# Modulation strips as per-partition columns, the scale multiplied in behind the transposition, four ada buffers

## What was changed

The two halves of the scale, and those of the shift, are no longer spread over all partitions. VectorE copies a strip's four groups of partial sums from PSUM to SBUF, and `mod_columns` makes of each 128 of its columns a column per partition: a matmul with the strip as the stationary side and the two columns `C_BOTH` as the moving side, which sum the four partial sums of the sample (one column) and of the prompt (the other). `norm_g` and `b_ada` come in as 24 rows of 128 and are transposed once. The rows of `x` are multiplied by the inverse root alone, transposed, and then multiplied by the scale column (`full_part`) from PSUM into the buffer of `x`, from which the high and low parts are made. In the sample's tile the shift is added there too, and `sample_row` for scale and shift is gone. `w_ada` has four buffers for its first eight loads, `x` has five, `w_v` four. The order of the issues on SyncE, and of the work on TensorE, ScalarE and VectorE, is changed as shown; `strips` 2 and 3 stand one tile later.

```diff
+    c[p % 32 == 0, C_BOTH] = 1.0
+    c[p % 32 == 1, C_BOTH + 1] = 1.0
...
+        ada += [st.put(f"ada{b}", [P, 4, 512]) for b in range(2, 4)]
+        x_in.append(st.put("x_in4", [P, D]))
+        mod = st.put("mod", [P, D])
         c_silu = st.put("c_silu", [P, KD, 32])
+        mod_rows = st.put("mod_rows", [24, P])
+        strip_rows = [Plan(at).put(f"strip_rows{n}", [P, 512]) for n, at in enumerate((hb_at + 8192, ring_at))]
+        mod_cols = st.put("mod_cols", [P, 24])
+        s_col = st.put("s_col", [P, KD, 2])
+        shift_col = st.put("shift_col", [P, KD, 2])
...
+        ADA_BUF = (0, 1, 2, 3, 0, 1, 2, 3, 2, 3, 2, 3)
...
+        def hf(i):
+            rows = TILES[TILE_ORDER[i]][1]
+            return x_in[i % 5][:, 0:KD * rows].rearrange("p (k t) -> p k t", t=rows)
...
+                if n >= 4:
+                    sp.wait_ge(strip_half, n - 3 if n < 8 else n - 1)
+                sp.dma_start(ada[ADA_BUF[n]][:], wv[:, 4 * r:4 * r + 4, 512 * j:512 * j + 512]).then_inc(
+                    ada_loaded[ADA_BUF[n]], 16)
...
+                if i >= 5:
+                    sp.wait_ge(h_ready, i - 4)
+                sp.dma_start(x_in[i % 5][0:rows, :], a["x_rows"][c0:c0 + rows, :]).then_inc(x_loaded[i % 5], 16)
...
             ada_load(0)
             ada_load(1)
+            sp.dma_start(consts[:, 0:C_EARLY], a["const"][:, 0:C_EARLY]).then_inc(const_loaded, 16)
+            sp.dma_start(mod_rows[0:8, :], a["norm_g"][0:1, :].rearrange("o (k p) -> (o k) p", p=P)).then_inc(cols_loaded, 16)
+            sp.dma_start(mod_rows[8:24, :], a["b_ada"][0:1, 0:2 * D].rearrange("o (k p) -> (o k) p", p=P)).then_inc(
+                cols_loaded, 16)
+            x_load(0)
+            ada_load(2)
+            ada_load(3)
+            wv_load(0)
+            wv_load(1)
+            x_load(1)
+            wv_load(2)
+            wv_load(3)
             sp.wait_ge(zeroed, 2)
-            sp.dma_start(mod[0:2, :], a["b_ada"]).then_inc(mod_loaded, 16)
-            sp.dma_start(consts[:, 0:C_EARLY], a["const"][:, 0:C_EARLY]).then_inc(const_loaded, 16)
-            raw_load(0)
-            raw_load(1)
-            ada_load(2)
-            sp.dma_start(g_bc[:], a["norm_g"]).then_inc(mod_loaded, 16)
-            x_load(0)
-            ada_load(3)
-            raw_load(2)
-            raw_load(3)
-            for i in range(1, 6):
+            sp.dma_start(mod[0:2, :], a["b_ada"][:, 2 * D:3 * D]).then_inc(mod_loaded, 16)
+            for i in range(2, 5):
                 x_load(i)
-            for what, n in ((ada_load, 4), (ada_load, 5), (x_load, 6), (x_load, 7), (ada_load, 6), (ada_load, 7), (x_load, 8),
-                            (x_load, 9), (ada_load, 8), (ada_load, 9), (x_load, 10), (ada_load, 10), (ada_load, 11)):
+            for what, n in ((ada_load, 4), (ada_load, 5), (x_load, 5), (ada_load, 6), (ada_load, 7), (x_load, 6), (x_load, 7),
+                            (ada_load, 8), (ada_load, 9), (x_load, 8), (ada_load, 10), (x_load, 9), (ada_load, 11), (x_load, 10)):
...
+                if j < 4:
+                    pe.wait_ge(strip_copied, j + 1)
+                else:
+                    pe.wait_ge(part_ready, j - 3)
                 for r in range(2):
                     n = 2 * j + r
-                    pe.wait_ge(ada_loaded[n % 2], 16 * (n // 2 + 1))
+                    ada_ready(pe, n)
                     for c in range(4):
-                        m = pe.matmul(psum[32 * c:32 * c + 32, b, :], c_silu[:, 4 * r + c, :], ada[n % 2][:, c, :],
-                                      start=(r == 0), stop=(r == 1))
+                        m = pe.matmul(psum[32 * c:32 * c + 32, 7 if j < 4 else 6, :], c_silu[:, 4 * r + c, :],
+                                      ada[ADA_BUF[n]][:, c, :], start=(r == 0), stop=(r == 1))
                     m.then_inc(strip_half, 1)
+            def mod_columns(j):
...
+                pe.wait_ge(strip_copied, j + 2)
+                for c in range(4):
+                    at = 2 * (4 * j + c)
+                    m = pe.matmul(psum[:, 6, at:at + 2], strip_rows[j // 3][:, P * c:P * c + P], consts[:, C_BOTH:C_BOTH + 2],
+                                  start=True, stop=True)
+                m.then_inc(mod_mm, 1)
...
+                pe.wait_ge(x_scaled, i + 1)
                 if i >= 2:
-                    pe.wait_ge(h_ready, i - 1)
+                    pe.wait_ge(hf_ready, i - 1)
                 dst = turned(i, rows)
                 for k in range(KD):
-                    m = pe.transpose(dst[:, k, :], x_in[i % 4][0:rows, k * P:k * P + P], ident[0:rows, 0:rows])
+                    m = pe.transpose(dst[:, k, :], x_in[i % 5][0:rows, k * P:k * P + P], ident[0:rows, 0:rows])
                 m.then_inc(xt_done, 1)
...
-                if i == 0:
-                    split_done(pe, 1)
-                    split_done(pe, 3)
                 hi, lo = h_cols(1, c0, c0 + rows), h_cols(0, c0, c0 + rows)
                 for k in range(KD):
+                    if i == 0 and k == 4:
+                        x_turn(1)
+                    if i == 0 and k % 2 == 0:
+                        split_done(pe, k // 2)
...
+            pe.wait_ge(cols_loaded, 32)
+            pe.transpose(psum[:, 7, 0:24], mod_rows[:], ident[0:24, 0:24]).then_inc(cols_turned, 1)
+            x_turn(0)
             pe.wait_ge(c_ready, 1)
             strips(0)
-            pe.wait_ge(const_loaded, 16)
-            spread(0)
+            mod_columns(0)
             strips(1)
-            spread(1)
-            x_turn(0)
-            x_turn(1)
+            mod_columns(1)
             for i in range(11):
                 values(i)
                 if i + 2 < 11:
                     x_turn(i + 2)
-                if i in (1, 3, 6, 8):
-                    strips({1: 2, 3: 3, 6: 4, 8: 5}[i])
-                if i == 4:
-                    pe.wait_ge(part_ready, 4)
-                    for j in range(4):
-                        sample_row(j, j, 68 if j < 2 else 4)
+                if i in (2, 4, 6, 8):
+                    strips(1 + i // 2)
+                if i in (3, 5):
+                    mod_columns((1 + i) // 2)
                 if i in (7, 9):
...
+                act.wait_ge(hf_ready, i + 1)
+                if i == 5:
+                    act.wait_ge(mod_mm, 3)
+                nc.scalar.copy(h_cols(1, c0, c0 + rows), hf(i)).then_inc(hi_ready, 1)
...
-            raw_high(0)
-            raw_high(1)
             square(0)
-            raw_high(2)
-            raw_high(3)
-            square(1)
             for i in range(11):
                 high_part(i)
-                for m in {0: (2,), 1: (3, 4), 2: (5, 6)}.get(i, (i + 4,)):
-                    if m < 11:
-                        square(m)
+                if i == 0:
+                    raw_high(0)
+                    raw_high(1)
+                    square(1)
+                    raw_high(2)
+                if i == 1:
+                    raw_high(3)
+                    square(2)
+                    square(3)
+                elif 4 <= i + 2 < 11:
+                    square(i + 2)
                 if i:
...
+            def copy_strips(j):
+                dve.wait_ge(strip_half, 2 * j + 2)
+                if j:
+                    dve.wait_ge(mod_mm, j)
+                dve.tensor_copy(strip_rows[j // 3][:], bank(7)).then_inc(strip_copied, 1)
...
+            def scale_columns():
+                dve.wait_ge(mod_mm, 2)
+                link(dve.tensor_tensor(s_col[:], pairs(0), both(16), ALU.add))
+                link(dve.scalar_tensor_tensor(s_col[:], s_col[:], 1.0, both(0), ALU.add, ALU.mult))
+            def shift_columns():
+                dve.wait_ge(mod_mm, 4)
+                dve.tensor_tensor(shift_col[:], pairs(16), both(8), ALU.add).then_inc(part_ready, 1)
+                dve.wait_ge(part_ready, 1)
...
+                x = x_in[i % 5][0:rows, :]
+                dve.tensor_scalar(x, x, small[0:rows, 48 + i:49 + i], None, ALU.mult).then_inc(x_scaled, 1)
+            def full_part(i):
                 rows = TILES[TILE_ORDER[i]][1]
-                scale = g_bc if i == SAMPLE_AT else s_bc
-                x = x_in[i % 4][0:rows, c]
-                return dve.scalar_tensor_tensor(x, x, small[0:rows, 48 + i:49 + i], scale[0:rows, c], ALU.mult, ALU.mult)
-            def x_norm(i):
-                root_inverse(i)
-                if i == SAMPLE_AT:
-                    dve.wait_ge(row_copied, 4)
-                times_scale(i).then_inc(x_scaled, 1)
+                dve.wait_ge(xt_done, i + 1)
+                x, h = turned(i, rows), hf(i)
+                scale = lambda n, cols: s_col[:, :, n:n + 1].broadcast_to([P, KD, cols])
+                if i != SAMPLE_AT:
+                    dve.tensor_tensor(h, x, scale(1, rows), ALU.mult).then_inc(hf_ready, 1)
+                    return
+                dve.tensor_tensor(h[:, :, 4:rows], x[:, :, 4:rows], scale(1, rows - 4), ALU.mult)
```

(165 more changed lines are left out.)

25 lines of the change are left out of this document (4 added, 21 removed).

## The program it belongs to

```python
mod = jnp.einsum("nd,de->ne", jax.nn.silu(c), w_ada) + b_ada          # w_ada: 1024 x 3072
shift, scale, gate = jnp.split(mod[:, None, :], 3, axis=-1)
h = _rmsnorm(x, norm_g) * (1.0 + scale) + shift                       # x: rows x 1024
z = jnp.einsum("nld,de->nle", h, w_in)                                # split into q, k, v, gates, ...
...                                                                   # four branches
y = jnp.concatenate([b * silu(gp) for b, gp in zip(branches, gate_paths)], axis=-1)
x = x + gate * jnp.einsum("nle,ed->nld", y, w_out);  y = _rmsnorm(x, final_g)
```

## The kernel as it stood

| | before |
|---|---|
| median of 3 runs, us | 412.6 (403.64 to 416.97) |
| profiled execution: its time, us | 403.64 |
| its span on the slowest core, us | 401.8 |
| mean granted TensorE clock, 8 cores | 0.926 to 0.951 |
| TensorE busy | 353.0 us, 88% |
| VectorE / ScalarE / GpSimd busy | 182.6 / 141.1 / 93.9 us |
| TensorE's share of the chain that ended last | 77% |
| TensorE busy, 0 to 20, 20 to 30, 30 to 40 us | 3.87, 5.69, 5.83 us |
| TensorE busy, 40 to 60, 60 to 80, 80 to 100 us | 19.34, 20.00, 20.00 us |
| moved by DMA in the same six stretches | 244, 266, 156, 268, 267, 147 GB/s |

### Its profile

One profiled execution on the slowest core, in us unless ns is written; L12 is line 12 of the kernel. 1 busy time (PEld: TensorE's weight loads), 2 busy tenths in 40 slices (PEclk: granted clock), 3 DMA queues, 4 the chain that ended last, 5 costly groups with the idle time before them and its releaser, 6 DMA issues.

```text
span 401.8 us, 5849 instructions; the slowest of 8 cores (394.2 to 401.8 us)
## 1 busy us (share of the span) xinstructions
PE 353.0 (88%) x2372; PEld 295.0 (73%) x2372; DVE 182.6 (45%) x324; ACT 141.1 (35%) x249; POOL 93.9 (23%) x66
## 2 busy tenths in 40 slices
PE   1155999999999999999895999989999798899993
PEld 0003988677679789999895889779888687677682
DVE  2135644623311412223468544563455677771434
ACT  1225643241220313032341163133466557640132
POOL 0004001010010200070697000100209657760000
PEclk9999999999999999999997999988999899757999
DMA  7994897808930241159535944741011221500002
GB/s 205 283 267 153 253 285 247 278 32 275 326 110 26 77 166 54 52 136 334 164 104 68 170 147 151 60 150 54 2 54 53 77 83 54 210 2 0 0 2 104
DMA packets 18371, 52.91 MB, mean 132 GB/s; under 512 B 2711, under 2 KB 3000, under 8 KB 18214
## 3 DMA queue, kind: packets, MB, share of 16 engines
q1 hardware_dynamic: 15544, 43.88, 36.7%
q0 software_dynamic: 2800, 8.65, 7.3%
HBM read 47.97 MB, written 4.57 MB: 131 GB/s over the span
## 4 chain that ended last, share of the span: by engine, by line
PE 77%; DMA 8%; DVE 7%; ACT 3%; issue 3%; SPq 0%; DVEq 0%; ACTq 0%
PE psum L658 17%; PE psum L659 16%; PE psum L660 16%; DMA ada<-w_ada 6%; PE psum L803 5%; PE psum L842 5%; PE psum L817 4%; PE psum L675 3%; PE psum L704 2%; DMA w_raw<-w_tiles 2%; DVE w_lo L1275 2%; PE psum L691 1%; DVE z_u L1373 1%; DVE lg L1444 1%; ACT w_hi L1019 1%
## 5 line engine op out<-in xcount | busy, mean ns | idle before, releaser
L658 PE MATMUL psum<-h_hi_b,w_hi 128*128 128x260 f32 (+3 forms) x288 | 87.8, 305 | 7.6 <-ACT gates L1060 5.7
L659 PE MATMUL psum<-h_lo_b,w_hi 128*128 128x260 f32 (+3 forms) x288 | 86.7, 301 | 0.0
L660 PE MATMUL psum<-h_hi_b,w_lo 128*128 128x260 f32 (+3 forms) x288 | 86.4, 300 | 0.0
L658 PEld LDWEIGHTS psum<-h_hi_b,w_hi 128*128 128x128 f32 x288 | 56.5, 196 | 10.5 <-ACT gates L1060 6.3
L659 PEld LDWEIGHTS psum<-h_lo_b,w_hi 128*128 128x128 f32 x288 | 56.6, 197 | 0.0
L660 PEld LDWEIGHTS psum<-h_hi_b,w_lo 128*128 128x128 f32 x288 | 56.6, 197 | 0.0
L1275 DVE TENSOR_TENSOR w_lo<-w_raw,w_hi 128x1024 fp32r<-128x1024 f32 x26 | 34.3, 1324 | 43.9 <-ACT w_hi L1019 43.8
L1019 ACT CAST w_hi<-w_raw 128x1024 fp32r<-128x1024 f32 x26 | 27.1, 1048 | 31.1 <-DMA w_raw<-w_tiles 14.1
L650 POOL TENSOR_SCALAR w_raw<-w_raw,y_t 128x1024 f32<-128x1024 f32 x8 | 24.4, 3050 | 27.8 <-DVE wo L1285 27.8
L675 PE MATMUL psum<-ada,c_silu 128*32 128x512 f32 x96 | 15.4, 752 | 10.2 <-DMA ada<-w_ada 10.2
L571 POOL DMA_DIRECT2D v_dram<-v_stage x11 | 6.2, 566 | 77.5 <-ACT v_stage L1029 77.5
(11 more groups left out here) (237 smaller groups left out, 671.6 us busy)
## 6 DMA issues: line engine op xcount, KB each, us to landing
w_raw<-w_tiles SPq DMA_DIRECT2D x26, 512.0 KB, 4.5
ada<-w_ada SPq DMA_DIRECT2D x12, 1024.0 KB, 9.6
x_in<-x_rows SPq DMA_DIRECT2D x10, 512.0 KB, 7.8
w_raw<-w_out SPq DMA_DIRECT2D x9, 512.0 KB, 3.3
w_raw<-w_v SPq DMA_DIRECT2D x4, 512.0 KB, 11.2
consts<-const SPq DMA_DIRECT2D x1, 1947.0 KB, 12.9
v<-v_dram POOLq DMA_DIRECT2D x4, 384.0 KB, 8.1
v<-v_dram POOLq DMA_DIRECT2D x1, 1536.0 KB, 13.4
```

The costliest lines, as they stand in the source:

```text
L658: pe.matmul(out, hi, mhi, start=start, stop=False)
L659: pe.matmul(out, hi, mlo, start=False, stop=False)
L660: return pe.matmul(out, lo, mhi, start=False, stop=stop)
```

## Expected

TensorE, nearly always busy from the first value matmul, was taken as the bound. The earlier start gained about nothing; minus 2.6 us net in the stream took 403.6 to 401. Forecast 401.5 us, range 393 to 411.

## On the chip

The edit cost 4.0% of the run time.

The kernel after took 423.3 us (median of 12 runs, 419.18 to 427.35), the kernel before 412.6 us (median of 13 runs that spread from 403.64 to 425.23). Some runs of before and of later kernels were disturbed ones (the cores of one die at a lower clock), the profiled one of the kernel with x load 9 alone ahead among them, and the ratios leave them out. The ratio of after to before is 1.0396, 95% interval 1.0339 to 1.0453: 4% slower, which sets it against some 407 us of before and not 412.6. The profiled execution took 423.19 us, its span on the slowest core is 421.4 us; the other cores stand between 411.1 and 419.9, where those of before stood between 394.2 and 401.8.

A forecast was written before the change was run, and what follows sets the result against it.

The forecast's parts named there:

- Ninth x load stands behind an ada load that waits for a strip: SyncE's queue, values stage: strongest way to slower; with the added VectorE and ScalarE passes, stalls at every tile give 413 us.
- With four buffers that wait goes: Chain before the first value matmul: the 14.97 us wait for the second pair of ada loads disappears.
- the first value matmul at 35 us: Start of TensorE's value matmuls: summed from x landing, scaling, transposition, strips and w_v parts; about 35 us, 5.5 earlier.
- Most of that is given back inside the first tile: First tile's last quarter waits for w_v's fourth part until 45.7 us; ends about 47.7 against 47.95, so start gains about nothing.
- 2.6 us net from the sample rows less the column matmuls: TensorE's stream: sample rows of 3.53 us go, eight two-column matmuls come at most 0.25 us each, rather 0.11.
- One more VectorE pass per tile as a threat to every tile: Values stage: one more VectorE and ScalarE pass per tile in the chain; with the late ninth x load, 413 us.

## Looking back

### Why the prediction was wrong

It forecast little change (401.5 us, range 393 to 411, 9% for slower by over 2%); the kernel took 423.3 us, 4% slower (ratio 1.0396). The main cause is one load in the wrong place of a queue that issues in program order. The load of x for tile 9 (counted from 0) was put behind a `w_ada` load that waits for the fifth modulation strip. It was issued at 92.60 us, landed at 104.30, and TensorE stood idle; before, it had been issued by 66 us, where such loads took 5.7 to 8.5 us to land, so that it was there over 20 us ahead of the transposition of its tile at 96.6 us. With the x loads moved ahead of such `w_ada` loads, and nothing else changed, the kernel took 409.7 instead of 423.3 us (ratio to before 1.0031); with only that one load moved, 411.2 (1.0114).

Step by step:

- *"Ninth x load stands behind an ada load that waits for a strip": named, and left out of the sum.* The prediction saw the order and made it the way to slower, priced, together with slower tiles, at 413 us. This is the step that failed: it wasn't a risk but certain from the program order, and it could have been worked out. The load could not be issued before the fifth strip, which the order on TensorE puts behind tile 6, and it was needed one tile (5.7 us) and half a strip (1 us) later, where loads of x took 7.8 us to land in the page of before and the square, the root and the scaling behind it take 2.5. From these an estimate of the wait is about 4 us. It was 7.3, as the load took not 7.8 but 11.7 us, with two `w_ada` loads, another x load and two weight loads issued within 4 us of it.
- *What such a late load costs* is more than its wait. From the slowest core before to the slowest core after, the time between the transpositions of tiles 8 and 10 grew by 12.4 us. The wait itself is 7.3. VectorE works in order and stood before the rows of tile 9, so the scaled copy and the low part of tile 8, whose transposition was long done, came late as well: 1.1 us more of waiting. And the clock: with TensorE idle the granted clock of 100 to 110 us is 0.68 (before 1.00), a mix of 1.2 and 2.4 GHz, and value matmuls took 0.43 us apart instead of 0.23, until 113.8. That makes another 3.2 on this tile's transposition, the spread behind it and tile 8's matmuls; the rest, 0.8, is a wait for tile 7's low part behind the strip. The Trainium skill says, in "Perfetto Trace Analysis", section "Tensor Engine Instruction (MATMUL, LD_WEIGHTS)", that VectorE and ScalarE keep strict order, while TensorE may pull weight loads ahead; the trace agrees: VectorE idled 12.15 us before the inverse root of tile 9 with tile 8's work behind it.
- *"With four buffers that wait goes", and the first value matmul at 35 us: right for the time (median of the cores 35.2), wrong for the gain.* It was set against 40.73 us, the page's core before. That core was the last of eight to start; their median is 37.7, so the gain was 2.5 us and not 5.5. That the time itself fits is in part luck, as two terms of its sum erred in opposite ways: on the slowest core after (36.05 us) the first rows of x landed 1.1 us earlier than the sum needs (15.7 and not 16.8), and the two strips with their copies and column matmuls took 9.2 and not 7 us. The gain was no more since the first strip stood behind the transposition of x, which waits for that load. With the x loads ahead, the cast of `w_v`'s last part forward on ScalarE (the two repairs) and the strip put ahead of it as well, the first value matmul starts at 30.6 us and not at 34.1, and the time was 402.0 us after 405.7 (ratios to before 0.9906 and 0.9966, with intervals that just overlap).
- *"Most of that is given back inside the first tile": right in its mechanism, but it is more than a give-back.* The last quarter of the first tile waits for a part of `w_v` whose cast stands behind tile 1's on ScalarE. The prediction had 45.7 us for its arrival, 47.8 was measured on the slowest core, and the next transposition, put at the end of 47.7, ended at 51.8. Of the missing 4 us, 1.0 is the later start, 1.1 the transposition at the low clock (1.72 and not 1; the granted clock of 40 to 50 us is 0.67) with the hand-overs, and 2.0 the low clock behind the wait (0.32 us per value matmul instead of 0.18, and 1.9 us for the transposition). Against the median core of before, the first tile is done 4.9 us later. With that cast moved forward alone the kernel took 419.45 instead of 423.3 us, and the first tile was done 3.6 us earlier.
- *2.6 us net from the sample rows less the column matmuls: about right.* With both repairs the stage from the first to the last tile takes 69.3 us, before 72.4. The eight two-column matmuls of this stage took 0.95 us per four, 1.9 in all (0.9 had been put at the likelier price); the four row matmuls that went had taken 3.5.
- *One more VectorE pass per tile as a threat to every tile: not so.* With the pass made twice in ten tiles, on top of both repairs, the kernel took 4.8 us more, of 12.2 us of added work, and 1.9 of them were there by the end of the first tile.

So the new form of the computation is not slower. With the two orders repaired (the x loads ahead, and the `w_v` cast forward) it takes 405.7 us, a ratio to before of 0.9966 (0.9931 to 1.0000), and with the strip ahead as well 402.0, 0.9906 (0.9865 to 0.9946). The change as made lost 13.6 us by the order of SyncE's issues and 3.9 by that of ScalarE's casts, each repaired alone, and 17.6 came back with both.

On DMA engines and waits the Trainium skill, in "DMA: Bandwidth & Descriptors", section "Anatomy of one DMA — SWDGE (gpsimd) path", says that they do not wait on semaphores; each wait is made by the issuing sequencer ahead of the issue. The traces agree: SyncE's longest wait for a strip was 20.5 us, and in 60 to 70 us the DMA engines moved 21 GB/s, before 247.

### What to carry to other kernels

When loads of several streams share one issuing queue, write down for each load what its own wait needs and what the waits ahead of it in the queue need; a load is issued at the latest of these, and its landing must be set against its first use, with the landing time of a busy stretch. Here the x loads, whose buffers were free earlier, stood behind loads that waited for later work, and putting them ahead took 13.6 us off. When the start of a stage is compared, take the median of all cores, as the core on the page may be the odd one: here it started its value matmuls 3 us behind the median. And repair the order before judging a new form of the computation: here one line of order hid a form that is no slower.

### What the runs showed of the hardware

- A load of 272 KB took 11.7 us to land when five others (2 of 1 MB, 3 of 512 KB) were issued within 4 us of it, in a stretch of 324 GB/s.
- A product of 128 x 1024 float32 with a per-partition column took VectorE 0.75 us from SBUF to SBUF; the same size from PSUM, with the scale column broadcast as a second tensor operand, took 1.22. Splitting one pass of 1.28 in two therefore cost 0.7 us, and not 1.3.
- A column matmul (stationary 128 x 128 float32, two moving columns) took 0.26 us at the start and 0.24 later in the stage. The profile records two passes for each: eight passes with two columns took 0.95 us, and the eight with 128 columns of a transposition 1.03, so the number of columns hardly counted.
- While GpSimd added to large tiles (3 operations, 4.5 to 6.7 us each on the slowest core after), one VectorE subtraction that else takes 1.22 us took 7.77, and before, in the same stretch, an addition of 128 x 16 took 5.25. Both kernels have this; that the one causes the other was not tried. On the slowest core after, TensorE then waits 5.8 us, and this core takes 288.5 us from the last tile's copy to the end, where the slowest before takes 283.2; the medians of the cores are 283.3 and 284.4. With both orders repaired it is not needed to explain the difference.
